# A two-layer encoder step in split fp32: smaller first load pieces, a later first mean, and a last gate tile multiplied by token halves

## The edit

The opening's x and weights arrive in five pieces instead of four: the first two carry one tile of x and two tiles of weights each. The first mean is put before tile 9 of group 1 instead of tile 6. In the last embedding group the eight gate tiles are multiplied for 144 tokens and then for the other 144, into two banks, and the chain behind them (gate input, sigmoid, product, addition, square, gain, mean) runs for each half by itself.

```diff
-FIRST_PIECES = [(range(0, KD // 4), (0, KD // 2)), (range(KD // 4, KD // 2), (KD, KD + KD // 2)),
-                (range(KD // 2, 3 * KD // 4), (KD // 2, KD)), (range(3 * KD // 4, KD), (KD + KD // 2, 2 * KD))]
-WARM_UP, MEAN_AT = 18, 6
+FIRST_PIECES = [(range(0, 1), (0, KD // 4), False), (range(1, 2), (KD // 4, KD // 2), False),
+                (range(KD // 4, KD // 2), (KD, KD + KD // 2), True), (range(KD // 2, 3 * KD // 4), (KD // 2, KD), False),
+                (range(3 * KD // 4, KD), (KD + KD // 2, 2 * KD), True)]
+WARM_UP, MEAN_AT = 18, 9
...
 # ScalarE, last embedding group
+                        if phase is PHASES[-1] and turn is None and n == phase.groups - 1:
+                            for half, cols in enumerate(TOKEN_HALVES):
+                                act.wait_ge(gate_in_done, gate_base(phase) + 1 + i + half)
+                                nc.scalar.activation(gate_act[:, cols], gate_in[:, cols], ACT.Sigmoid) \
+                                    .then_inc(gate_act_done, 1)
+                            return
...
             nc.scalar.preload_act_table_set("sqrt_and_others")
-            final_gain(STAGES - 1, KD - 1)
+            for half, cols in enumerate(TOKEN_HALVES):
+                act.wait_ge(x_new, (STAGES - 1) * KD + half)
+                nc.scalar.activation(y_rows[:, KD - 1, cols], x[:, KD - 1, cols], ACT.Copy,
+                                     scale=gain[:, STAGES - 1, one(KD - 1)]).then_inc(x_gained, 1)
...
 # VectorE, last embedding group
+            def last_chunk(phase, n, first, second):
+                product_of_p = second
+                for half, cols in enumerate(TOKEN_HALVES):
+                    if half == 0:
+                        dve.wait_ge(last_half, 1)
+                    else:
+                        dve.wait_ge(tiles_done, phase.first_group + 1 + n)
+                    product = (first, bank[5])[half][:, 0:TOK // 2]
+                    nc.vector.tensor_tensor(gate_in[:, cols], product, rstd[:, cols], ALU.mult).then_inc(gate_in_done, 1)
+                    dve.wait_ge(gate_act_done, gate_base(phase) + 1 + n + half)
+                    nc.vector.tensor_tensor(hidden[0][:, cols], gate_act[:, cols], product_of_p[:, cols], ALU.mult) \
+                        .then_inc(pair_free, 1)
+                    dve.wait_ge(pair_free, phase.first_pair + 1 + n + half)
+                    nc.vector.tensor_tensor(x[:, n, cols], hidden[0][:, cols], x[:, n, cols], ALU.add).then_inc(x_new, 1)
+                    dve.wait_ge(x_new, (STAGES - 1) * KD + half)
+                    nc.vector.tensor_tensor(last_square[:, cols], x[:, n, cols], x[:, n, cols], ALU.mult) \
+                        .then_inc(last_squared, 1)
...
 # TensorE, final mean
-                    pe.wait_ge(last_squared, 1)
                     for half, cols in enumerate(TOKEN_HALVES):
+                        pe.wait_ge(last_squared, half + 1)
                         nc.tensor.matmul(bank[7 - half][:, cols], mean_w[:], last_square[:, cols], start=False, stop=True) \
                             .then_inc(mean_done, 1)
...
 # TensorE, first group
-                                    if k % (KD // 2) == 0:
-                                        pe.wait_ge(w_lo_done if o == 1 else first_lo_done, 2 if k > 0 else 1)
+                                    if o == 0 and k in (0, KD // 4, KD // 2):
+                                        pe.wait_ge(first_lo_done, 4 * k // KD + 1)
+                                    if o == 1 and k in (0, KD // 2):
+                                        pe.wait_ge(w_lo_done, 2 * k // KD + 1)
...
 # TensorE, last gate tile
+                        if by_halves and operand is xg:
+                            pe.wait_ge(w_lo_done, parts + 2)
+                            for half, cols in enumerate(TOKEN_HALVES):
+                                moving = [part[:, :, cols] for part in xg]
+                                for k in ks:
+                                    last = product((out, bank[5])[half][:, 0:TOK // 2], slot, tile + k, moving, k, TOK // 2,
+                                                   k == ks[0], k == ks[-1])
+                                if half == 0:
+                                    last.then_inc(last_half, 1)
+                            continue
```

More of the change, by code:

```diff
@@ L271, in build @@
         lru_landed = [sem("lru_landed0"), sem("lru_landed1")]
-        raw_first = [sem(f"raw_first{piece}") for piece in range(3)]
+        raw_first = [sem(f"raw_first{piece}") for piece in range(len(FIRST_PIECES) - 1)]
         first_hi_done, first_lo_done = sem("first_hi_done"), sem("first_lo_done")
-        x_landed = [sem(f"x_landed{piece}") for piece in range(4)]
+        x_landed = [sem(f"x_landed{piece}") for piece in range(len(FIRST_PIECES))]
         vecs_landed, p_landed = sem("vecs_landed"), sem("p_landed")
@@ L283, in build @@
         squared, summed_squares, first_squared = sem("squared"), sem("summed_squares"), sem("first_squared")
-        last_squared, first_added = sem("last_squared"), sem("first_added")
+        last_squared, first_added, last_half = sem("last_squared"), sem("first_added"), sem("last_half")
         consts, mean_done, std_done, rstd_done = sem("consts"), sem("mean_done"), sem("std_done"), sem("rstd_done")
@@ L345, in _ @@
             first = PHASES[0]
-            for piece, (ks, (lo, hi)) in enumerate(FIRST_PIECES):
+            for piece, (ks, _, _) in enumerate(FIRST_PIECES):
                 sp.dma_start(x[:, ks[0]:ks[-1] + 1, :], a["x"][:, ks[0]:ks[-1] + 1, :]).then_inc(x_landed[piece], 16)
@@ L534, in final_gain @@
                     .then_inc(x_gained, 1)
-            for piece, (ks, (lo, hi)) in enumerate(FIRST_PIECES):
+            for piece, (_, (lo, hi), _) in enumerate(FIRST_PIECES):
                 act.dma_start(raw[0][:, lo * P:hi * P], group_dram(PHASES[0], 0)[0, :, lo * P:hi * P]) \
@@ L540, in _ @@
             act.wait_ge(vecs_landed, 16)
-            for piece, (ks, (lo, hi)) in enumerate(FIRST_PIECES):
+            for piece, (ks, (lo, hi), completes) in enumerate(FIRST_PIECES):
                 act.wait_ge(x_landed[piece], 16)
@@ L546, in _ @@
                 nc.scalar.activation(w_hi[0][:, lo * P:hi * P], raw[0][:, lo * P:hi * P], ACT.Copy) \
-                    .then_inc(w_hi_done if piece % 2 else first_hi_done, 1)
+                    .then_inc(w_hi_done if completes else first_hi_done, 1)
             w_split((PHASES[0], None, 1, 1), 0)
@@ L823, in _ @@
             dve.wait_ge(vecs_landed, 16)
-            for piece, (ks, (lo, hi)) in enumerate(FIRST_PIECES):
+            for piece, (ks, (lo, hi), completes) in enumerate(FIRST_PIECES):
                 for k in ks:
                     xg_low(0, k)
-                dve.wait_ge(w_hi_done if piece % 2 else first_hi_done, piece // 2 + 1)
+                dve.wait_ge(w_hi_done if completes else first_hi_done,
+                            sum(p[2] == completes for p in FIRST_PIECES[:piece + 1]))
                 nc.vector.tensor_tensor(w_lo[0][:, lo * P:hi * P], raw[0][:, lo * P:hi * P],
                                         w_hi[0][:, lo * P:hi * P].bitcast(F32), ALU.subtract) \
-                    .then_inc(w_lo_done if piece % 2 else first_lo_done, 1)
+                    .then_inc(w_lo_done if completes else first_lo_done, 1)
             w_split((PHASES[0], None, 1, 1), 0)
@@ L983, in step @@
                     first, second = (bank[2 * slot_of(phase, b) + o][:, 0:TOK] for o in range(2))
+                    if phase is PHASES[-1] and turn is None and n == phase.groups - 1:
+                        last_chunk(phase, n, first, second)
+                        return
                     if phase is PHASES[0] and turn is None and n == 0:
@@ L1164, in _ @@
                 run_groups(dve, phase, step)
-            dve.wait_ge(x_new, (STAGES - 1) * KD)
-            nc.vector.tensor_tensor(last_square[:], x[:, KD - 1, :], x[:, KD - 1, :], ALU.mult).then_inc(last_squared, 1)
-            dve.wait_ge(x_gained, KD)
+            dve.wait_ge(x_gained, KD + 1)
             for half, lo, hi in LAST_PIECES:
@@ L1401, in step @@
                         return
+                    by_halves = phase is PHASES[-1] and turn is None and n == phase.groups - 1
                     for o, (out, operand, ks, opens, closes) in enumerate(outs):
+                        if by_halves and operand is xg:
[8 more added lines that the diff above has]
+                            continue
                         if kind == "qkv" and o == 1 and n > 1:
```

## The computation

```python
def layer_forward(x, p_i, norm_g, w1g, w1u, w1d, w2g, w2u, w2d, w_pe, w_pg, mix):
    x = x + 0.5 * swiglu(rmsnorm(x, norm_g[0]), w1g, w1u, w1d)
    y, st = mix(rmsnorm(x, norm_g[1]))
    x = x + y
    x = x + 0.5 * swiglu(rmsnorm(x, norm_g[2]), w2g, w2u, w2d)
    x = x + (p_i @ w_pe) * jax.nn.sigmoid(rmsnorm(x, norm_g[3]) @ w_pg)
    return x, st
...
    y_prompt = rmsnorm(xp, final_norm_g)
    y_sample = rmsnorm(xs, final_norm_g)
```

## The kernel as it stood

| | |
|---|---|
| median of 3 runs | 1189.72 us (1189.6 to 1190.09) |
| the profiled execution's own time, and its span | 1188.74 us, 1187.0 us |
| TensorE busy | 1171.9 us (99%) |
| VectorE, ScalarE, GpSimd busy | 793.3, 583.4, 155.5 us |
| granted TensorE clock, mean | 0.997 |
| TensorE's waits in the first 60 us | 1.1 us for a constant, 0.6 for the sum of squares, 0.4 for the first low weight part |
| start to start of 288-column products | 0.13 us |

### Its profile

One profiled execution on the slowest core, in us unless ns is written; L12 is line 12 of the kernel. 1 busy time (PEld: TensorE's weight loads), 2 busy tenths in 40 slices (PEclk: granted clock), 3 DMA queues, 4 the chain that ended last, 5 costly groups with the idle time before them and its releaser, 6 DMA issues.

```text
span 1187.0 us, 23338 instructions
## 1 busy us (share of the span) xinstructions
PE 1171.9 (99%) x8992; PEld 1163.4 (98%) x8992; DVE 793.3 (67%) x1175; ACT 583.4 (49%) x862; POOL 155.5 (13%) x190
## 2 busy tenths in 40 slices
PE   9999999999999999999999999999999999999996
PEld 9999999999999999999999999999998999999996
DVE  7665655677768666565886655556989856655566
ACT  6444444466645444434564443434795544443353
POOL 0000011212232000012220000111307300000122
PEclk9999999999999999999999999999999999999998
DMA  6555444743345454354464454445453654444542
GB/s 240 180 175 166 141 160 150 272 141 107 107 156 189 162 177 161 130 168 167 155 212 149 170 177 140 150 160 189 150 166 124 202 180 151 172 155 143 173 146 97
DMA packets 37645, 193.22 MB, mean 163 GB/s; under 512 B 4017, under 2 KB 6209, under 8 KB 26065
## 3 DMA queue, kind: packets, MB, share of 16 engines
q1 hardware_dynamic: 35968, 186.81, 46.9%
q0 software_dynamic: 1040, 4.51, 1.0%
q10 hardware_dynamic: 576, 1.05, 0.3%
HBM read 188.78 MB, written 3.58 MB: 162 GB/s over the span
## 4 chain that ended last, share of the span: by engine, by line
PE 93%; DVE 4%; ACT 2%; DMA 1%; issue 1%; SPq 0%; DVEq 0%; ACTq 0%
PE bank L1189 30%; PE bank L1190 30%; PE bank L1191 30%; PE bank L1222 1%; DVE w_lo L797 1%; DMA raw<-in_up 1%; DVE conv L931 1%; DVE u_ext L944 0%; ACT w_hi L518 0%; PE bank L1236 0%; PE bank L1206 0%; PE bank L1238 0%; DVE conv L960 0%; PE bank L1250 0%; PE bank L1263 0%
## 5 line engine op out<-in xcount | busy, mean ns | idle before, releaser
L518 ACT ACTIVATE w_hi<-raw 128x1024 fp32r<-128x1024 f32 (+2 forms) x410 | 370.7, 927 | 341.4 <-PE bank L1191 328.2
L797 DVE TENSOR_TENSOR w_lo<-raw,w_hi 128x1024 fp32r<-128x1024 f32 (+2 forms) x410 | 449.4, 1114 | 79.2 <-ACT w_hi L518 77.2
L1189 PE MATMUL bank<-xg_hi,w_hi 128*128 128x288 f32 x1536 | 456.6, 297 | 0.6 <-DVE w_lo L828 0.4
L1190 PE MATMUL bank<-xg_lo,w_hi 128*128 128x288 f32 x1536 | 453.3, 295 | 0.0
L1191 PE MATMUL bank<-xg_hi,w_lo 128*128 128x288 f32 x1536 | 451.1, 294 | 0.0
L1189 PEld LDWEIGHTS bank<-xg_hi,w_hi 128*128 128x128 f32 x1536 | 288.8, 188 | 1.7 <-issue 1.1
L1191 PEld LDWEIGHTS bank<-xg_hi,w_lo 128*128 128x128 f32 x1536 | 289.1, 188 | 0.0
L1190 PEld LDWEIGHTS bank<-xg_lo,w_hi 128*128 128x128 f32 x1536 | 288.3, 188 | 0.4
L1189 PE MATMUL bank<-h_hi,w_hi 128*128 128x288 f32 x704 | 208.0, 295 | 0.0
L1190 PE MATMUL bank<-h_lo,w_hi 128*128 128x288 f32 x704 | 207.7, 295 | 0.0
L1191 PE MATMUL bank<-h_hi,w_lo 128*128 128x288 f32 x704 | 206.6, 294 | 0.0
(11 more groups left out here) (188 smaller groups left out, 1272.4 us busy)
## 6 DMA issues: line engine op xcount, KB each, us to landing
raw<-in_up SPq DMA_DIRECT2D x85, 1024.0 KB, 4.8
raw<-in_down SPq DMA_DIRECT2D x64, 704.0 KB, 4.0
raw<-in_qkv SPq DMA_DIRECT2D x24, 512.0 KB, 4.6
raw<-in_ple SPq DMA_DIRECT2D x16, 640.0 KB, 3.8
raw<-in_lru_in SPq DMA_DIRECT2D x12, 512.0 KB, 4.7
raw<-in_lru_o SPq DMA_DIRECT2D x8, 640.0 KB, 3.8
raw<-in_wo SPq DMA_DIRECT2D x4, 1024.0 KB, 5.2
raw<-in_lru_g SPq DMA_DIRECT2D x8, 512.0 KB, 5.2
```

The costliest lines, as they stand in the source:

```text
L518: nc.scalar.activation(w_hi[slot][:, cols], raw[slot][:, cols], ACT.Copy).then_inc(w_hi_done, 1)
L797: nc.vector.tensor_tensor(w_lo[slot][:, cols], raw[slot][:, cols], w_hi[slot][:, cols].bitcast(F32), ALU.subtract).then_inc(w_lo_done, 1)
L1189: nc.tensor.matmul(out, w_hi[slot][:, cols], hi[:, k, 0:width], start=start, stop=False)
L1190: nc.tensor.matmul(out, w_hi[slot][:, cols], lo[:, k, 0:width], start=False, stop=False)
```

## Forecast, written ahead of the run

TensorE was taken to bound the kernel (99% busy); the opening's +0.4 us and the tail's −0.3 us summed to +0.1 us, nothing measurable. Predicted 1189.8 us, range 1189.0 to 1190.8.

## Timing with the edit

The edit hardly moved the run time (+0.26%).

The changed kernel takes 1193.14 us (median, 1192.38 to 1193.63) against 1189.88 for the kernel before, run beside it (1188.84 to 1190.78): a ratio of 1.0026, 95% interval 1.0017 to 1.0035, so 2.0 to 4.2 us slower. The profiled execution took 1192.43 us.

A forecast was written before the change was run, and what follows sets the result against it.

The forecast's parts named there:

- the price of a narrow product: Last gate tile: 144-column products should take some 0.066 us each, scaled from 0.08 at 192, leaving the tile at 3.2 us.
- The tail's chain: Tail: first half's chain fits into the second half's products; second sigmoid ends about 0.25 us earlier, root starts about 0.3 earlier.
- the term of the mean: Opening, group 1: mean at tile 9 leaves tile 8 stalled, then the mean still paid; opening ends 0.3 to 0.5 us later.
- the term of the pieces: Opening: smaller pieces only remove the first product's 0.39 us wait; no cost counted for them, sum of squares not moved.
- The early first product: Opening: first real product about 0.4 us earlier, a gain that only lengthens the stall at tile 8 of group 1.
- The named way to a slower end: Opening: stall of about 1.5 us instead of 0.64 halves TensorE's clock over one 6.3 us group, about 1193 us; slower: chance 0.03.

The follow-up runs named there:

- The run with 192 and 96 columns: Kernel before with only the tail change, its gate products 192 tokens wide in the first half and 96 in the second; 1192.3 us in one run.
- the opening alone: Kernel before with only the five smaller-first pieces and the first mean at tile 9, tail as before; 1192.26 us, ratio 1.0014 (1.0005 to 1.0023).
- the one with the fifth issue: Kernel before with its last x piece (tiles 6 and 7) issued as two loads; single time 1190.25 us, beside 1188.93 for the kernel before.

## Looking back

### Why the prediction was wrong

**The outcome, and its main cause.** The forecast was no measurable change, 1189.8 us; measured were 1193.14 against 1189.88, 3.26 us slower (2.0 to 4.2 by the interval). The main cause is the last gate tile: cut in two token halves, its 24 products of 288 columns became 48 of 144, and each of those took 0.111 us instead of half of 0.132. That made 5.32 us of 3.18, 2.14 us more of TensorE time on the path to the end, of which the chain by halves gave 0.43 back. With the tail change alone the kernel was slower by a ratio of 1.0018 (1.0009 to 1.0027), and the path from the last projection tile to the final reciprocal was 1.71 us longer. The opening adds about 1.1 us, of which the smaller pieces, which the forecast let cost nothing, make 0.8.

**The step that failed: the price of a narrow product.** The forecast took one row of the trace, a 192-column product followed 0.08 us later by the next, and scaled it to 0.066 us at 144 columns. That row stood in a pair with a 480-column product. The same four products in a later turn of the kernel before, with the weight loads on TensorE's load track, show what it hid (start, us, engine, line):

```profile
335.40 0.25 PE L1237 MATMUL bank<-stay_hi,ones 128*128 128x192 f32 x1
335.49 0.41 PE L1238 MATMUL bank<-stay_lo,from_here 128*128 128x480 f32 x1
...
335.40 0.19 PEld L1238 LDWEIGHTS bank<-stay_lo,from_here 128*128 128x128 f32 x1
335.51 0.19 PEld L1239 LDWEIGHTS bank<-stay_lo,ones 128*128 128x128 f32 x1
335.73 0.19 PEld L1236 LDWEIGHTS bank<-stay_hi,from_here 128*128 128x128 f32 x1
335.84 0.19 PEld L1237 LDWEIGHTS bank<-stay_hi,ones 128*128 128x128 f32 x1
```

Among products of split parts no two loads of a full weight tile start closer than 0.107 us in any of the eight traces. The load for the 480-column product starts together with the 192-column product, and the 480-column product follows 0.08 to 0.09 us behind; the load after it comes 0.11 us later, and the next one only 0.22 us after that, when the 480-column product has had its time. So a pair takes 0.33 us for two loads, and the wide product gives the loads the time that the narrow one does not. Where every product is narrow and brings its own weights, nothing gives it. The changed kernel shows both in one place: its first narrow product, behind a full one, is followed after 0.07 us (1174.05 and 1174.12), the later ones after 0.11. The price could have been read in the trace of the kernel before: its warm-up products, 128 columns wide and each with a load of a full tile, start 0.11 us apart from 5.97 us on. The run with 192 and 96 columns settles it: both went at 0.11 us a product, so neither the columns nor a slower rate for narrow operands sets the time. That it is the load, and not something else that each product pays, rests on the distances of the loads in the traces; no run used one loaded tile for both halves. Full products at 0.132 us lie only 0.02 above that floor; a cut by tokens saves no more than that on each product, and doubles their count. The Trainium skill's page "TensorE: Matmul & The Clock Gate", section "LDWEIGHTS (loading the stationary operand)", puts a load at its number of columns over 1.2, in nanoseconds; for 128 columns that is an estimate of 107 ns, and by it 48 products would take 5.1 us. The trace agrees: 111 ns.

**The tail's chain was sized right.** The forecast had it 0.3 us shorter by halves; it was 0.43 us shorter, 3.26 us from the end of the products to the reciprocal instead of 3.69. The first half's chain did run beside the second half's products. The gain was real and the products took it back five times over.

**The opening: the term of the mean right, the term of the pieces missing.** The forecast said that the mean's old place covered the wait of tile 8 for its low weight part, and that moving it makes tensor work stall there and then pay the mean, 0.3 to 0.5 us. With the mean moved alone, tile 10 of group 1 started 2.58 us after the sum of squares instead of 2.24: 0.34 us. But the forecast let the sum of squares end when it did before, and gave no reason. With the smaller pieces it ended at 18.25 to 18.85 us in three traces, without them at 17.65 to 17.89 in five: 0.8 us later by their means (18.60 and 17.79). With the opening alone the kernel was slower by a ratio of 1.0014 (1.0005 to 1.0023).

Ahead of the sum of squares ScalarE makes the high part of group 1's weights, and in all eight traces it begins that 0.02 to 0.03 us after these weights land: at 11.71 us in the kernel before, 12.30 in the changed one. The load did not land late because it was issued late. With the old pieces, the last of them issued as two loads, group 1's load was issued at 4.05 us, later than in either kernel (3.38 and 3.85); it landed at 11.86, and the sum of squares ended at 17.80. The DMA views give the size and the us from issue to landing, in the kernel before, in the changed one, and in the one with the fifth issue:

```profile
raw<-in_up SPq DMA_DIRECT2D x1, 1024.0 KB, 8.3
...
raw<-in_up SPq DMA_DIRECT2D x1, 1024.0 KB, 8.5
...
raw<-in_up SPq DMA_DIRECT2D x1, 1024.0 KB, 7.8
```

What the smaller pieces changed is how much the DMA engines moved early on. From 3 to 7 us, in the kernel before and in the changed one (the last two columns are the busy share of the DMA engines and the GB/s that they moved):

```profile
3.00:7.00 4.00, 4.00 (x25) 4.00 (x25) 0.61 (x2) 2.27 (x4) 0.00 (x0) 1.00 1.00 371
...
3.00:7.00 4.00, 4.00 (x21) 4.00 (x21) 1.17 (x3) 2.96 (x5) 0.00 (x0) 1.00 0.95 318
```

In the three traces with the smaller pieces the engines moved 308 to 318 GB/s there, at a busy share of 0.95 to 0.99; in the five with the old ones 364 to 371, at 0.99 to 1.02. From 7 to 11.5 us all eight moved 417 to 425. The 0.2 MB that are missing at 7 us take some 0.5 us at that rate, by this estimate most of the 0.8. What arrived later came late: ScalarE began 0.57 us earlier (5.17 instead of 5.74) and then stood idle for x tiles 2 and 3, on which it began at 7.54, 8.26 and 8.40 us instead of 7.13 to 7.31, and group 1's weights landed behind them. Why the smaller pieces moved less, by their size or by what was issued beside them, was not tried.

**The early first product was worth nothing.** It started 0.23 us earlier, not 0.4, since the warm-up products then held TensorE (the last of them started at 7.84 us). The forecast let the gain end in the stall at tile 8 of group 1; it was gone before that. The products behind it had to wait for their split parts, and TensorE began group 1 at 14.78 us instead of 14.53. In the other two traces with the smaller pieces the first product started even earlier (7.02 and 7.67 us instead of 8.10) and group 1 began 1.00 and 0.88 us later than before. That the gain would come to nothing was right, by another way than the forecast's.

**The named way to a slower end was another.** The prediction feared a fall of the granted clock in the longer stall. The stall was 1.28 us, and the changed kernel's clock stayed at 1.00, the 2.4 GHz level, in every stretch from 10 to 1180 us (the column behind the engines' busy times, ahead of the DMA share):

```profile
15.00:20.00 5.00, 3.72 (x28) 3.48 (x27) 4.33 (x5) 3.45 (x4) 0.00 (x0) 1.00 0.41 172
20.00:25.00 5.00, 5.00 (x38) 4.89 (x37) 4.79 (x6) 2.23 (x3) 0.00 (x0) 1.00 0.94 318
```

In one of the eight traces, that with the opening alone, the clock did fall, far from the opening:

```profile
902.80:906.20 3.40, 3.16 (x13) 3.16 (x14) 3.40 (x7) 2.47 (x5) 3.40 (x6) 0.50 0.00 0
```

TensorE had waited 0.90 and 0.80 us just before; these two waits stand in all eight traces (0.89 to 0.90 and 0.80 to 0.81 us), and seven show no fall behind them. The timed runs have the same mean clock with and without the change: 0.996 for the changed kernel, for the tail alone and for the kernel before that ran beside the latter. The time that the prediction named, about 1193 us, was met by two other costs, by chance.

**What the sum leaves open.** 1.7 us of the tail and 1.1 of the opening (the pieces 0.8, the mean 0.3) make 2.8 of the 3.26 us measured, inside the interval. The spans of the two first profiles differ by as much as 3.7 because a weight load near 930 us landed 0.5 to 1.2 us earlier, counted from the table load at 814.81, in that one execution of the kernel before than in all seven other traces, two of which have neither the new pieces nor the new tail. TensorE waited 0.58 to 1.13 us for it in six of the seven; in the seventh, with the opening alone, TensorE was 0.8 us further back after the fall of the clock.

### What to carry to other kernels

Before cutting a product's moving operand into narrower ones, find the distance at which weight loads follow each other when nothing hides them: below that, a narrower product is not a shorter one. A short interval behind a long product is no price for a row of short ones. When a first piece is made smaller so that work starts sooner, look at when the second and third pieces arrive: an engine that starts earlier and then waits has gained nothing for those behind it.

### What the runs showed of the hardware that was not expected

Products with a full 128x128 weight tile go at 0.111 us each whether 96, 144 or 192 columns wide, against 0.132 at 288. A stall of TensorE of 1.28 us in the opening left its granted clock at 1.00. The trace with the opening alone shows a fall to 0.50 for 3.4 us behind waits of 0.90 and 0.80 us that seven other traces pass at 1.00. With the first x and weight pieces cut in two, the DMA engines moved 308 to 318 GB/s from 3 to 7 us instead of 364 to 371, about as busy. When a load was issued did not order when it landed: issued at 3.28 to 4.05 us with the old pieces, group 1's weights landed at 11.71 to 11.95, the one issued last at 11.86; issued at 3.66 to 3.85 with the smaller ones, they landed at 12.30 to 12.90.
